# Expert weights in loads of 4 MB instead of 2 MB, features spread over partitions in halves of the depth

**Trace summary.** How to read it: one execution, slowest core, us unless ns; L and a number is a source line. 1 busy time by engine, 2 the same in 40 slices (tenths; PEclk the granted TensorE clock), 3 DMA queues, 4 the chain that set the end, 5 groups by cost and what they waited for, 6 DMA issues and landing times.

```text
span 1821.9 us, 27614 instructions
## 1 busy us (share of the span) xinstructions
PE 1716.2 (94%) x11073; PEld 914.1 (50%) x11073; DVE 509.0 (28%) x1224; ACT 302.3 (17%) x680; POOL 307.9 (17%) x475
## 2 busy tenths in 40 slices
PE   3799999999999999998999999999999999999996
PEld 1357666666666666774453543534435344353342
DVE  1226145545655562115101102011010120111204
ACT  2001123323333231104000100011001101011003
POOL 0021012202222122000102304013031040220401
PEclk8899999999999999999999999999999999999998
DMA  9985277665776664831799999999999999999994
GB/s 305 404 312 161 73 217 234 198 201 198 248 223 187 218 194 130 267 135 47 326 428 427 428 427 429 428 428 429 428 429 428 428 428 429 428 429 428 428 428 185
DMA packets 173848, 573.95 MB, mean 315 GB/s; under 512 B 11811, under 2 KB 103293, under 8 KB 148227
## 3 DMA queue, kind: packets, MB, share of 16 engines
q1 hardware_dynamic: 169582, 563.93, 79.6%
q0 software_dynamic: 3040, 5.90, 1.1%
q10 hardware_dynamic: 1175, 3.40, 0.7%
HBM read 567.78 MB, written 5.65 MB: 315 GB/s over the span
## 4 chain that ended last, share of the span: by engine, by line
PE 39%; DMA 8%; issue 4%; ACT 1%; DVE 1%; POOL 0%; DVEq 0%; POOLq 0%
PE PS L2012 17%; PE PS L2046 11%; DMA ring<-in_w_up 8%; PE PS L1450 5%; PE PS L2000 4%; PE PS L1990 1%; PE PS L2036 1%; ACT xs L2082 0%; DVE x L2184 0%; ACT xs L2081 0%; DVE x L2202 0%; POOL pw L2228 0%; POOL x L2255 0%; DVEq L1936 0%; DVEq L1949 0%
## 5 line engine op out<-in xcount | busy, mean ns | idle before, releaser
L2012 PE MATMUL PS<-ring,xt 128*64 128x512 f32 x2048 | 489.7, 599 | 22.4 <-DMA ring<-in_w_up 12.3
L2012 PEld LDWEIGHTS PS<-ring,xt 128*64 128x64 f32 x2048 | 194.5, 137 | 284.2 <-issue 190.3
L2046 PE MATMUL PS<-ring,att 128*64 128x512 f32 x1024 | 227.5, 593 | 0.0
L770 PE MATMUL PS<-ring 128*64 128x320 f32 (+1 forms) x1134 | 218.6, 436 | 3.2 <-DMA ring<-in_w_in 2.7
L2242 POOL TENSOR_TENSOR x<-x,tmp 128x512 f32<-128x512 f32 (+1 forms) x84 | 106.4, 1267 | 593.1 <-DVE tmp L2140 593.1
L2046 PEld LDWEIGHTS PS<-ring,att 128*64 128x64 f32 x1024 | 116.8, 137 | 95.6 <-issue 58.3
L2140 DVE TENSOR_TENSOR tmp<-PS,catT 128x512 f32<-128x512 f32 (+1 forms) x84 | 57.8, 689 | 277.4 <-PE PS L2000 277.4
L2151 DVE TENSOR_TENSOR sgt<-sgt,PS 128x512 f32<-128x512 f32 x16 | 11.0, 687 | 411.3 <-ACT sgt L2088 411.3
L770 PEld LDWEIGHTS PS<-ring 128*64 128x64 f32 (+1 forms) x1134 | 96.4, 148 | 44.9 <-issue 10.7
L1450 PE MATMUL PS<-h,pick 128*64 128x512 f32 x408 | 107.6, 601 | 1.7 <-DVE pick L1462 1.7
L1593 PE MATMUL PS<-catT,ring 128*128 128x320 f32 x384 | 104.5, 433 | 0.0
(11 more groups left out here) (475 smaller groups left out, 1821.5 us busy)
## 6 DMA issues: line engine op xcount, KB each, us to landing
ring<-in_w_up SPq DMA_DIRECT2D x64, 2048.0 KB, 20.3
ring<-in_w_gate SPq DMA_DIRECT2D x64, 2048.0 KB, 18.7
ring<-in_w_down SPq DMA_DIRECT2D x64, 2048.0 KB, 21.8
ring<-in_w_ada SPq DMA_DIRECT2D x43, 2048.0 KB, 10.7
ring<-in_w_in SPq DMA_DIRECT2D x28, 1024.0 KB, 8.1
ring<-in_w_out SPq DMA_DIRECT2D x16, 1024.0 KB, 9.5
catT<-in_w_ada SPq DMA_DIRECT2D x5, 2048.0 KB, 11.5
ring<-in_w_in SPq DMA_DIRECT2D x1, 3072.0 KB, 20.6
```

The costliest lines, as they stand in the source:

```text
L770: m = nc.tensor.matmul(PS[r, j, 0:T], wbuf[:, j, k, r], hT[:, k, :], start=(k == 0), stop=(k == KT - 1), skip_group_check=True)
L2012: m = nc.tensor.matmul(PS[C * g:C * g + C, c, :], xt[:, 4 * q + k, :], unit(u, FE)[:, k, 512 * g:512 * g + 512], start=(q == 0 and k == 0) ...
L2046: m = nc.tensor.matmul(PS[C * (c % 2):C * (c % 2) + C, 4 + c // 2, :], att[:, 2 * (q % 2) + k, q // 2, :], unit(u, D)[:, k, 512 * c:512 * ...
```

**Old kernel.**

| what | value |
|---|---|
| time, median of 3 | 1827.19 us |
| the profiled execution's own time | 1823.64 us |
| its span | 1821.9 us |
| granted TensorE clock, mean | 0.984 |
| TensorE busy | 1716.2 us, 94% |
| VectorE, ScalarE, GpSimd busy | 509.0, 302.3, 307.9 us |
| bytes moved | 573.95 MB, mean 315 GB/s |

**Task.**

```python
D_MODEL = 2048; N_EXPERTS = 16; TOP_K = 2; D_EXPERT = D_MODEL // 2

def run_block(args):
    toks, e = args
    xb = h[toks]
    act = jax.nn.silu(xb @ w_gate[e]) * (xb @ w_up[e])
    return act @ w_down[e]

yb = lax.map(run_block, (row_tok.reshape(n_blocks, MOE_BLOCK), block_e))
y = yb.reshape(R, D) * row_w[:, None].astype(yb.dtype)
return jnp.zeros_like(h).at[row_tok].add(y.astype(h.dtype))
```

**Modification.** The input features are assigned to partitions in halves of the depth instead of quarters: a partition holds eight neighbouring features of a half, 32 KB in one row. Ten of the twelve units of a block are loaded in pairs, 4 MB in one transfer into one of three double slots with a semaphore `ld_d` of its own; the first block, and the last two units of every block, are loaded singly. TensorE takes two units of gate, then two of up, and so on, and waits once for each pair. So that the transposed rows fit the new assignment, the gather reads its right operand in runs of four elements out of every eight, and the transposes of the activations take every fourth column.

```diff
+    ld_d = [sem(f"ld_d{j}") for j in range(3)]
-    w_gate = A["w_gate"][0].rearrange("e (q p k) n -> e q p (k n)", q=4, p=P)
+    w_gate = A["w_gate"][0].rearrange("e (q p k) n -> e q p (k n)", q=2, p=P)
...
     def load_unit(eng, e, u):
 
-        src = (w_gate, w_up)[u % 2][at(e), u // 2] if u < 8 else w_down[at(e), u - 8]
-        eng.dma_start(ring[:, (u % 6) * UNIT:(u % 6 + 1) * UNIT], src.rearrange("e p n -> p (e n)")).then_inc(ld_e[u % 6], 16)
+        eng.dma_start(ring[:, (u % 6) * UNIT:(u % 6 + 1) * UNIT],
+                      rows_of(e, u // 2)[:, (u % 2) * UNIT:(u % 2 + 1) * UNIT]).then_inc(ld_e[u % 6], 16)
+
+    def rows_of(e, d):
+
+        src = ((w_gate, w_up)[d % 2][at(e), d // 2] if d < 4 else w_down[at(e), d - 4])
+        return src.rearrange("e p n -> p (e n)")
+
+    def load_two(eng, e, d):
+
+        eng.dma_start(ring[:, d % 3 * 2 * UNIT:(d % 3 + 1) * 2 * UNIT], rows_of(e, d)).then_inc(ld_d[d % 3], 16)
+
+    def landed(pe, b, u):
+
+        if isinstance(b, int) and b == 0:
+            pe.wait_ge(ld_e[u % 6], 16 * (u // 6) + 16)
+        elif u >= 10:
+            pe.wait_ge(ld_e[u % 6], 16 * b + 32)
+        elif u % 2 == 0 and u // 2 == 2:
+            pe.wait_ge(ld_d[2], 16 * b)
+        elif u % 2 == 0:
+            pe.wait_ge(ld_d[u // 2 % 3], 32 * b - 16 + 16 * (u // 6))
...
+    def spaced(i, c):
+        return h2[:, i, 1024 * (c // 2):1024 * (c // 2) + 1024].rearrange("p (m k) -> p m k", k=8)[:, :, 4 * (c % 2):4 * (c % 2) + 4]
 
     def gather(pe, b):
...
-                                     h2[:, i, 512 * c:512 * c + 512], start=(i == 0), stop=(i == 2),
+                                     spaced(i, c), start=(i == 0), stop=(i == 2),
...
-                for u in range(12):
-                    sp.wait_ge(used[u % 6], 2 * b + u // 6)
+                for d in range(5):
+                    for v in range(2):
+                        sp.wait_ge(used[2 * (d % 3) + v], 2 * b + d // 3)
+                    load_two(sp, e, d)
+                for u in (10, 11):
+                    sp.wait_ge(used[u % 6], 2 * b + 1)
                     load_unit(sp, e, u)
...
-                for q in range(4):
-                    for c in range(2):
-                        u = 2 * q + c
-                        pe.wait_ge(ld_e[u % 6], 32 * b + 16 * (u // 6) + 16)
+                for u in range(8):
+                    c, q = u // 2 % 2, u // 4 * 2 + u % 2
+                    landed(pe, b, u)
...
-                                            sgt[:, 256 * (f // 2) + f % 2:256 * (f // 2) + 256:2], ident[:, :])
+                                            sgt[:, f:FE // 2:FT // 2], ident[:, :])
...
-                    pe.wait_ge(ld_e[u % 6], 32 * b + 32)
+                    landed(pe, b, u)
```

More of the change, by code:

```diff
@@ L1430, in phase_mix @@
     ld_e = [sem(f"ld_e{j}") for j in range(6)]
+    ld_d = [sem(f"ld_d{j}") for j in range(3)]
     used = [sem(f"used{j}") for j in range(6)]
-    w_gate = A["w_gate"][0].rearrange("e (q p k) n -> e q p (k n)", q=4, p=P)
-    w_up = A["w_up"][0].rearrange("e (q p k) n -> e q p (k n)", q=4, p=P)
-    w_down = A["w_down"][0].rearrange("e (q p k) n -> e q p (k n)", q=4, p=P)
+    w_gate = A["w_gate"][0].rearrange("e (q p k) n -> e q p (k n)", q=2, p=P)
+    w_up = A["w_up"][0].rearrange("e (q p k) n -> e q p (k n)", q=2, p=P)
+    w_down = A["w_down"][0].rearrange("e (q p k) n -> e q p (k n)", q=2, p=P)
     def load_unit(eng, e, u):
-        src = (w_gate, w_up)[u % 2][at(e), u // 2] if u < 8 else w_down[at(e), u - 8]
-        eng.dma_start(ring[:, (u % 6) * UNIT:(u % 6 + 1) * UNIT], src.rearrange("e p n -> p (e n)")).then_inc(ld_e[u % 6], 16)
+        eng.dma_start(ring[:, (u % 6) * UNIT:(u % 6 + 1) * UNIT],
[14 more added lines that the diff above has]
+            pe.wait_ge(ld_d[u // 2 % 3], 32 * b - 16 + 16 * (u // 6))
     shrow = ring[0:NC9, 3 * UNIT:3 * UNIT + 27 * P]
@@ L2005, in experts @@
                 pe.wait_ge(xt_ev, b + 1)
-                for q in range(4):
-                    for c in range(2):
-                        u = 2 * q + c
-                        pe.wait_ge(ld_e[u % 6], 32 * b + 16 * (u // 6) + 16)
[L2010 to L2020, removed]
+                for u in range(8):
+                    c, q = u // 2 % 2, u // 4 * 2 + u % 2
+                    landed(pe, b, u)
+                    for k in range(4):
+                        for g in range(2):
+                            m = nc.tensor.matmul(PS[C * g:C * g + C, c, :], xt[:, 4 * q + k, :],
+                                                 unit(u, FE)[:, k, 512 * g:512 * g + 512],
+                                                 start=(q == 0 and k == 0), stop=(q == 3 and k == 3),
+                                                 skip_group_check=True)
+                        if k == 3:
+                            m.then_inc(used[u % 6], 1)
+                        step = 2 * u + k // 2
+                        if k % 2 and 1 <= step <= NBK and h == 0 and not isinstance(j, int):
+                            send_back(j, step - 1)
                 if h == 1:
```

**Estimate beforehand.** The prediction took the loads to bound the kernel from 911 to 1776 us; 0.9% of 905 us times 0.78 gave 6 us won, with queue and tail adding no loss: 1821 us, range 1811 to 1831.

**Outcome.** New time over old: 1.0093, so slower.

The changed kernel took 1843.17 us (median of 4 runs, 1841.73 to 1846.37) against 1826.63 us before: 1.0093 times the time, interval 1.0076 to 1.0111. The profiled span grew from 1821.9 to 1840.0 us. The forecast was 1821 us.

A forecast was written before the change was run, and what follows sets the result against it.

The forecast's parts named there:

- the loads bound the stage: Expert blocks, 911 to 1776 us: DMA always busy at 428 GB/s, 58.7 us a block, so TensorE's order is off the path.
- longer rows raise the rate: Loads in 32 KB rows: 1214 ns instead of two of 612, 0.9% less, on 78% of the bytes, 6 us won.
- TensorE needs 53 us a block: Expert blocks: twelve units of 3.43 us, some 9.3 us before down, 2.6 us average sending back, against 58.7 us of loads.
- a double slot comes free 13 us after its load landed: First down load, the worst case: must be free 19.6 us after landing, so some 6 us remain and the queue stays fed.
- the tail: End of the blocks: unchanged, because the last two units still come singly.
- the gather's spaced operand: Strongest way to the other side: gather's 6.2 us doubles, slot free after 19 us, 3 us lost a block, about 1870 us.
- 6 us won: Whole forecast gain, from the load rate: 0.9% of 905 us times 0.78.

**Why the prediction was wrong.**

The main cause of the slowdown: the 12 MB ring of weights gives back its room in double slots of 4 MB in place of 2 MB, and TensorE, which needs 63.5 us for the one block in two that also sends results back, frees a double slot too late. The queue of loads runs dry once in each pair of blocks, seven times, and loses 1.6 to 4.0 us of transfer each time. With the loads single and all else of the change kept, the kernel took 1824.81 us, 0.9998 times the kernel before. With all 4 MB loads kept and only TensorE's matmuls that send back cut to a quarter of their columns, it took 1824.96 us, 1.0004 times.

- **That the loads bound the stage, so that only their rate or a stall of their queue moves the end: right, but TensorE is not off the path with it.** The time follows the loads; yet through each dry spell TensorE is busy all the time and the loads wait for it, and taking some 9 us of its work out of each pair won back the whole loss.
- **That longer rows raise the rate, a row of 32 KB taking 1214 ns in place of two of 612: right.** The packets recorded in the trace of the changed kernel have a median of 1214 ns for 32 KB; those of 16 KB before, 613. Between dry spells the changed kernel moves 430 to 433 GB/s against 428 to 429 before. With the 4 MB loads kept and rows of 16 KB the rate was 428 to 429, so the row makes it and not the size of the load. The page "DMA: Bandwidth & Descriptors" of the Trainium skill, section Bandwidth, gives 435.2 GB/s as the ceiling of the ports into the on-chip memory; the trace agrees, 433 stays below it, and there is little more to win.
- **That TensorE needs 53 us a block, 2.6 of them for sending back on average: wrong, and this is the step that failed.** The sending back was taken too short and spread over both blocks of a pair; the block whose rows were read for it is one that sends nothing back. A full step takes 1.06 us, from its start to that of the next gate/up matmul, some 12 us for all twelve in place of the 5 forecast for a pair, and all twelve fall into one block. From the gather before it to its own gather that block takes 63.5 us in the kernel before as in the changed one, more than the 58.8 us in which its weights come at 428 GB/s. In the other block, without sending back, TensorE needs some 51 us (53.9 from gather to gather in the kernel before, less 2.8 of waits for loads), catches up and waits. An average over a pair hid that the ring has to carry one block over. These are lines of the kernel before, the gathers (`h,pick`) of three blocks in turn and one step of sending back (`ysb,pwt`):

```profile
951.15 6.23 PE L1450 MATMUL PS<-h,pick 128*64 128x512 f32 x24
...
977.67 1.12 PE L2000 MATMUL PS<-ysb,pwt 128*128 128x512 f32 x2
978.73 1.94 PE L2012 MATMUL PS<-ring,xt 128*64 128x512 f32 x8
...
1014.69 6.23 PE L1450 MATMUL PS<-h,pick 128*64 128x512 f32 x24
...
1068.58 6.23 PE L1450 MATMUL PS<-h,pick 128*64 128x512 f32 x24
```

- **That a double slot comes free 13 us after its load landed, so that 6 us remain: wrong, in consequence.** 13 us holds for the block without sending back, where the slot of the first down load came free 13.8 us after the landing. In the other block it came free after 18.6 us, and the next load into it lost another 2.4 us between issue and landing; the two other slots hold only 19.4 us of transfer.
- **That the tail, from the last loads to the end of the blocks, stays, because the last two down units come singly: wrong.** What sets the tail is the last gate/up load, ahead of the gather, and that one was double: 30.1 us from its landing to the last down matmul's end, 26.6 before.
- **That the gather's spaced operand could double its 6.2 us, free a slot after 19 us and cost 3 us a block: the stall came, but not for this reason and in one block of two.** The gather takes 6.23 us as before, and with the loads single the new order, the gather and the transposes together cost nothing (1824.81 us).
- **The sum.** Forecast were 6 us won. The rate did give some 8 us, by an estimate from 432 against 428 GB/s over some 870 us of loads; some 23 us of dry spells and 3.5 us of tail stand against them, 18.6 us in the stage. Splitting the one load that goes out late, the first half of up, into two of 2 MB brought 1835.0 us, splitting the last gate/up load 1837.6 us, splitting both 1827.8 us, which is within the noise of the kernel before. Neither split alone mends the loss; how much of it belongs to slots freed in pairs and how much to units landing in pairs is not shown.

**What to carry to other kernels.**

When loads are made larger in a ring of the same size, count the ring in slots and follow one slot through the slowest iteration of the loop, not the mean one: time from landing to release, plus what the next issue loses before its data move (here 18.6 and 2.4 us), against the transfer time of the other slots (19.4). Here larger loads could be kept where TensorE is ahead and had to be split where it is behind and where its last input ends the chain; even so, with both those loads split, the kernel took 1827.8 us and was no faster than before. A gain of 1% in the rate of a transfer is lost by one gap of 1 us in every 100.

**What was not expected of the hardware.**

That a row of 32 KB moves faster than two of 16 KB was forecast, but 16 KB rows already kept the DMA engines busy at a share of 1.01, and it held in loads of equal size: 1214 ns against twice 613, and 430 to 433 GB/s against 428 to 429. A 4 MB load that found its queue all but empty took 12.1 us, 2.4 more than its bytes at the full rate. The page "DMA: Bandwidth & Descriptors" of the Trainium skill, section Anatomy of one DMA, puts the fixed cost of a transfer issued by GpSimd at about 2.0 us, mostly the confirmation at the end; the 2.4 us here, of an issue by SyncE, are near it, but this trace doesn't show how they are shared between start and end. The right operand of a matmul read in runs of four elements out of eight cost TensorE nothing: the 24 records of the gather take 6.23 us before and after, and the transposes behind them start 6.16 us after the gather in both.
